# Two hi runs ahead of two lo runs: the order of products and of producers in a streamed encoder layer

### What does this kernel compute?

```python
u = rms_norm(h, norm_pre)
qa, ka, va, za, qg, kg, vg, zg, lr, ga, gg = split_cols(u @ w_in)
oa = attn_prompt(...)                       # banded attention with sinks
y_a = (oa * jax.nn.silu(za)) @ w_branch_attn
log_a = jax.nn.log_sigmoid((lr @ w_forget_up + b_forget)) / GLA_TAU
og, new_state = gla_mix(qg, kg, vg, log_a, state)
og = rms_norm(og, gla_norm)
y_g = (og * jax.nn.silu(zg)) @ w_branch_gla
merged = sigmoid(ga + b_gate[:D_MODEL]) * y_a + sigmoid(gg + b_gate[D_MODEL:]) * y_g
h = h + rms_norm(merged @ w_out, norm_post)
```

### What does the change do?

Four things change. TensorE does the hi products of both items of a tile first and the lo products of both behind them, and its waits for bf16 copies go to the lo products. ScalarE and VectorE put the steps between the two items of a tile, from behind the kv tiles on (for the first turn behind the first output tile, both items come after the steps, as before). In the start, the first four key products need no wk_lo, the low-rank products come one weight item later, the load of the low-rank weights goes from ScalarE's queue to SyncE's behind the first eight items, and the squares of the first four x items go from GpSimd to ScalarE. The sums of squares of the second group are multiplied one slot later.

```diff
-        STEPS_FIRST = (AT["out"] + 1,)
+        def items_before_steps(tau):
+            if tau == AT["out"] + 1:
+                return 0
+            n = len(ITEMS_OF.get(tau, ()))
+            return 1 if tau > AT["kv"] and n == 2 else n
...
+                        if (n, j) == (0, 0):
+                            pe.wait_ge(s_hi, ITEM["wk", 0] + 1)
+                            for k in range(2):
+                                for q, xt in enumerate((hi, lo)):
+                                    pe.matmul(bank[K_BANK[0]][:, :], xt[0][:, k], wk_hi[:, k], start=k == 0 and q == 0, stop=False)
+                            wait_item(pe, ITEM["wk", 0])
+                            for k in range(2):
+                                pe.matmul(bank[K_BANK[0]][:, :], hi[0][:, k], wk_lo[:, k], start=False, stop=False)
+                            continue
...
-            def own_products(out, i, h, ut, ub, first, last, last_k=None):
+            def hi_products(out, i, h, ut, first, last_k=None):
...
+            def lo_products(out, i, h, ut, ub, last):
...
                     if (name, j) == ("gk", 0):
                         pe.wait_ge(s_wlo, h + 1)
-                        pe.wait_ge(s_ub, h + 1)
+                    hi_products(bank[acc_bank(a)], i, h, u_own, h == 0)
...
-                    ins = own_products(bank[acc_bank(a)], i, h, u_own, u_b, h == 0, h == 1)
+                for h, i in enumerate(ITEMS_OF[s]):
+                    slot = HL[i] % NHL
+                    if (name, j) == ("gk", 0):
+                        pe.wait_ge(s_ub, h + 1)
+                    ins = lo_products(bank[acc_bank(a)], i, h, u_own, u_b, h == 1)
...
-                    own_products(bank[pair_bank(m) + 1 - h], i, h, ag, ag_b, True, True).then_inc(s_used, 1)
+                    hi_products(bank[pair_bank(m) + 1 - h], i, h, ag, True)
+                for h, i in enumerate(ITEMS_OF[s]):
+                    if m == 0:
+                        pe.wait_ge(s_agb, (1, 5)[h])
+                    lo_products(bank[pair_bank(m) + 1 - h], i, h, ag, ag_b, True).then_inc(s_used, 1)
...
+                if i in X_ITEMS[:4]:
+                    act.activation(flat(squares_place(i)[:]), raw[RAW_AT[i]][:], ACT.Square).then_inc(s_sq, 1)
...
             for tau in range(N_S + 2):
-                if tau in STEPS_FIRST:
-                    steps(tau - 1)
+                items = ITEMS_OF.get(tau, ())
+                first = items_before_steps(tau)
...
-                for i in ITEMS_OF.get(tau, ()):
+                for i in items[:first]:
                     lo_part(i)
...
-                if tau not in STEPS_FIRST:
-                    steps(tau - 1)
+                steps(tau - 1)
+                for i in items[first:]:
+                    lo_part(i)
```

More of the change, by code:

```diff
@@ L426, in _ @@
                     load(i)
+                    if i == len(START_BUFFERS) - 1:
+                        sp.dma_start(lr_raw[:], w_lr).then_inc(s_lrw, 16)
                 if s == 1:
@@ L496, in start @@
                         keys_of(n, j // 4, [2 * j % HK, 2 * j % HK + 1])
-                    if j % 4 == 3:
-                        if j == 3:
+                    if j in (4, 7):
+                        if j == 4:
                             pe.wait_ge(s_lrlo, 2)
                         for n in range(2):
-                            low_rank_of(n, j // 4).then_inc(s_used, 1)
+                            low_rank_of(n, j // 7).then_inc(s_used, 1)
                 pe.wait_ge(s_set, 2)
-                for n in range(2):
-                    squares_of(n)
+                squares_of(0)
             def prefix(n, h):
@@ L513, in prefix @@
                 keys_of(n, h, range(HK))
+                if (n, h) == (2, 0):
+                    squares_of(1)
                 if h == 0:
@@ L551, in own_products @@
                     if k == HK - 1 and last_k:
-                        for s in last_k:
-                            pe.wait_ge(s, KT)
-                    pe.matmul(out[:, 0:2 * OWN], hi[slot][:, k], flat(ut[:, h * HK + k]), start=first and k == 0, stop=False)
+                        pe.wait_ge(last_k, KT)
+                    ins = pe.matmul(out[:, 0:2 * OWN], hi[slot][:, k], flat(ut[:, h * HK + k]), start=first and k == 0, stop=False)
+                return ins
+            def lo_products(out, i, h, ut, ub, last):
+                slot = HL[i] % NHL
                 wait_item(pe, i)
@@ L590, in tile @@
                         pe.wait_ge(s_wlo, h + 1)
-                        pe.wait_ge(s_ub, h + 1)
+                    hi_products(bank[acc_bank(a)], i, h, u_own, h == 0)
                     if name == "kv":
-                        pe.wait_ge(s_hi, i + 1)
                         for k in range(HK):
@@ L596, in tile @@
                             pe.matmul(bank[2 + j % 2][:, 0:2 * OTH], hi[slot][:, k], flat(u_oth[:, kk]), start=kk == 0, stop=False)
-                    ins = own_products(bank[acc_bank(a)], i, h, u_own, u_b, h == 0, h == 1)
+                    if name == "gv":
+                        hd = slice(j // 2 * GLA_DK, j // 2 * GLA_DK + GLA_DK)
+                        out = bank[2 + j % 2][:, 0:2 * P].rearrange("p (a d) -> p a d", a=2)
+                        for k in range(HK):
+                            kk = h * HK + k
+                            pe.matmul(out, hi[slot][:, k], ku[:, :, kk, hd], start=kk == 0, stop=False)
+                for h, i in enumerate(ITEMS_OF[s]):
+                    slot = HL[i] % NHL
+                    if (name, j) == ("gk", 0):
+                        pe.wait_ge(s_ub, h + 1)
+                    ins = lo_products(bank[acc_bank(a)], i, h, u_own, u_b, h == 1)
                     if name == "kv":
@@ L604, in tile @@
                     if name == "gv":
-                        hd = slice(j // 2 * GLA_DK, j // 2 * GLA_DK + GLA_DK)
-                        out = bank[2 + j % 2][:, 0:2 * P].rearrange("p (a d) -> p a d", a=2)
                         if j == 0:
                             pe.wait_ge(s_kub, (2, 4)[h])
-                        for k in range(HK):
-                            kk = h * HK + k
-                            pe.matmul(out, hi[slot][:, k], ku[:, :, kk, hd], start=kk == 0, stop=False)
                         for k in range(HK):
@@ L642, in branch @@
                         pe.wait_ge(s_aglo, (1, 5)[h])
-                        pe.wait_ge(s_agb, (1, 5)[h])
                         if h == 0:
                             pe.wait_ge(s_ttr, UNITS_A)
-                    own_products(bank[pair_bank(m) + 1 - h], i, h, ag, ag_b, True, True).then_inc(s_used, 1)
+                    hi_products(bank[pair_bank(m) + 1 - h], i, h, ag, True)
[3 more added lines that the diff above has]
+                    lo_products(bank[pair_bank(m) + 1 - h], i, h, ag, ag_b, True).then_inc(s_used, 1)
             def output(m, s):
@@ L652, in output @@
                     ge(pe, s_opair, p - 1)
+                out = bank[pair_bank(p) + m % 2]
                 for h, i in enumerate(ITEMS_OF[s]):
@@ L655, in output @@
                         pe.wait_ge(s_mlo, (HK, KT - 1)[h])
-                        pe.wait_ge(s_mbf, (HK, KT - 1)[h])
-                    own_products(bank[pair_bank(p) + m % 2], i, h, mrg, mrg_b, h == 0, h == 1, (s_mlo, s_mbf) if m == 0 and h == 1 else None).then_inc(s_used, 1)
+                    hi_products(out, i, h, mrg, h == 0, s_mlo if m == 0 and h == 1 else None)
+                for h, i in enumerate(ITEMS_OF[s]):
+                    if m == 0:
+                        pe.wait_ge(s_mbf, (HK, KT)[h])
+                    lo_products(out, i, h, mrg, mrg_b, h == 1).then_inc(s_used, 1)
             def window_squares(w, n):
@@ L900, in _ @@
             act.dma_start(norm[:], norms).then_inc(s_norm, 16)
-            act.dma_start(lr_raw[:], w_lr).then_inc(s_lrw, 16)
             act.preload_act_table_set("natural_log_exp_and_others")
@@ L1113, in _ @@
             for tau in range(N_S + 3):
-                if tau in STEPS_FIRST:
-                    steps(tau - 1)
-                for i in ITEMS_OF.get(tau, ()):
+                items = ITEMS_OF.get(tau, ())
+                first = items_before_steps(tau)
+                for i in items[:first]:
                     hi_part(i)
                     if tau == AT["kv"] + 1:
-                        other_tokens_rounded(ITEMS_OF[tau].index(i))
-                    if i == 6:
+                        other_tokens_rounded(0)
+                        other_tokens_rounded(1)
+                    if i == 8:
                         lr_hi()
-                if tau not in STEPS_FIRST:
-                    steps(tau - 1)
+                steps(tau - 1)
+                for i in items[first:]:
+                    hi_part(i)
         @block.vector
@@ L1435, in _ @@
                     forget_min(PRE - 1, P, bank[3][:, :], la[:])
-                for i in ITEMS_OF.get(tau, ()):
+                for i in items[:first]:
                     lo_part(i)
```

(22 more changed lines are left out.)

### What did one profiled run look like?

One profiled execution on the slowest core, in us unless ns is written; L12 is line 12 of the kernel. 1 busy time (PEld: TensorE's weight loads), 2 busy tenths in 40 slices (PEclk: granted clock), 3 DMA queues, 4 the chain that ended last, 5 costly groups with the idle time before them and its releaser, 6 DMA issues.

```text
span 686.3 us, 13640 instructions; the slowest of 8 cores (678.4 to 686.3 us)
## 1 busy us (share of the span) xinstructions
PE 647.5 (94%) x5274; PEld 531.6 (77%) x5274; DVE 540.0 (79%) x766; ACT 413.9 (60%) x727; POOL 270.9 (39%) x239
## 2 busy tenths in 40 slices
PE   2999999999899999999999999899999999989994
PEld 1876777764344798999888998778788998878994
DVE  5978877854757548445999989999999978998895
ACT  5514343666456535444644458788788977776781
POOL 2335452202000024000134128988888424653653
PEclk9999999999999999999999999999999999999997
DMA  8741121436324576755754489777799898888981
GB/s 255 238 160 63 53 71 62 126 132 210 109 81 124 162 205 201 230 162 172 246 166 164 143 267 317 246 249 276 244 333 307 286 311 304 296 278 297 323 316 65
DMA packets 44080, 141.51 MB, mean 206 GB/s; under 512 B 5116, under 2 KB 9852, under 8 KB 43888
## 3 DMA queue, kind: packets, MB, share of 16 engines
q1 hardware_dynamic: 43728, 140.49, 63.1%
q10 hardware_dynamic: 288, 0.15, 0.1%
HBM read 137.80 MB, written 2.82 MB: 205 GB/s over the span
## 4 chain that ended last, share of the span: by engine, by line
PE 60%; POOL 16%; issue 10%; DVE 7%; ACT 3%; DMA 3%; SPq 1%; POOLq 0%; DVEq 0%; ACTq 0%
PE banks L555 19%; PE banks L560 9%; PE banks L471 9%; PE banks L632 7%; POOL s L1599 6%; POOL bias L1598 5%; POOL mb L1543 2%; PE banks L611 2%; DVE low L1140 2%; PE banks L596 2%; POOL yw L1539 2%; DMA raw<-in_x_slab 1%; PE banks L480 1%; DMA raw<-in_w_gk 1%; PE banks L614 1%
## 5 line engine op out<-in xcount | busy, mean ns | idle before, releaser
L1140 DVE TENSOR_TENSOR low<-raw,parts 128x1024 bf16<-128x1024 f32 (+1 forms) x232 | 294.4, 1292 | 71.1 <-ACT parts L917 69.2
L917 ACT ACTIVATE parts<-raw 128x1024 fp32r<-128x1024 f32 (+1 forms) x246 | 255.4, 1048 | 122.5 <-PE banks L560 45.8
L555 PE MATMUL banks<-u_own,parts 128*128 128x272 f32 x1216 | 190.3, 299 | 6.0 <-DVE za L1262 2.5
L555 PEld LDWEIGHTS banks<-u_own,parts 128*128 128x128 f32 x1216 | 160.8, 189 | 19.4 <-issue 6.4
L560 PE MATMUL banks<-u_b,low 128*128 128x136 bf16 x1216 | 98.3, 224 | 0.0
L471 PE MATMUL banks<-wk_hi,parts 128*128 128x512 f32 x224 | 75.3, 409 | 13.2 <-DVE wk_lo L1134 13.2
L560 PEld LDWEIGHTS banks<-u_b,low 128*128 128x128 bf16 x1216 | 71.3, 98 | 8.8
L632 PE MATMUL banks<-kd_hi,parts 128*128 128x512 f32 x112 | 65.4, 584 | 3.5 <-DVE ku L1251 3.0
L471 PEld LDWEIGHTS banks<-wk_hi,parts 128*128 128x128 f32 x224 | 43.2, 193 | 28.0 <-DVE wk_lo L1134 13.1
L1610 POOL TENSOR_TENSOR sq<-raw 128x1024 f32<-128x1024 f32 x14 | 32.9, 2353 | 65.9 <-DVE red L1146 44.5
L1599 POOL COPY s<-nsink 68x1 f32<-68x1 f32 x32 | 47.8, 1494 | 0.5
(11 more groups left out here) (216 smaller groups left out, 1008.4 us busy)
## 6 DMA issues: line engine op xcount, KB each, us to landing
raw<-in_w_tiles SPq DMA_DIRECT2D x216, 512.0 KB, 4.9
raw<-in_x_pre SPq DMA_DIRECT2D x14, 512.0 KB, 4.8
raw<-in_x_slab SPq DMA_DIRECT2D x16, 448.0 KB, 4.2
raw<-in_w_gk SPq DMA_DIRECT2D x8, 512.0 KB, 9.8
xu_oth<-in_x_oth SPq DMA_DIRECT2D x1, 1472.0 KB, 11.6
xu_own<-in_x_own SPq DMA_DIRECT2D x1, 1088.0 KB, 10.7
x_res<-in_x_own SPq DMA_DIRECT2D x1, 1088.0 KB, 9.2
out_y<-o_out SPq DMA_DIRECT2D x4, 272.0 KB, 2.2
```

Source lines behind the costliest of these rows:

```text
L555: pe.matmul(out[:, 0:2 * OWN], hi[slot][:, k], flat(ut[:, h * HK + k]), start=first and k == 0, stop=False)
L917: act.activation(flat(hi[slot][:])[:, 0:n], raw[RAW_AT[i]][:, 0:n], ACT.Copy).then_inc(s_hi, 1)
L1140: dve.tensor_tensor(flat(low_place)[:, 0:n], raw[RAW_AT[i]][:, 0:n], flat(hi[slot][:])[:, 0:n].bitcast(f32), ALU.subtract).then_inc(s_lo, 1)
```

### What were the times without the change?

| What | Before |
|---|---|
| time, median of 3 runs | 688.05 us (687.77 to 688.92) |
| profiled execution, time | 688.11 us |
| its span, slowest core (7) | 686.3 us |
| spans of the eight cores | 678.4 to 686.3 us |
| granted TensorE clock, by core | 0.991 to 0.996 |
| TensorE busy | 647.5 us (94%), 5274 matmuls |
| VectorE busy | 540.0 us (79%) |
| ScalarE busy | 413.9 us (60%) |
| GpSimd busy | 270.9 us (39%) |
| chain that ended last | TensorE 60%, GpSimd 16%, issue 10%, VectorE 7%, ScalarE 3%, DMA 3% |

### Faster or slower?

Faster: a run takes 0.77% less time than it did.

The changed kernel takes 682.73 us (median of 4 runs, 680.97 to 683.66) against 688.05 us: 5.3 us less, a ratio of 0.9923 with a 95% interval of 0.9903 to 0.9944. Some executions fall into a slower state of the chip, in which the cores of one die take longer; medians and ratios here leave these out. The profiled execution took 682.07 us, its slowest core 680.0 us.

The account below looks back on a forecast made before the run. TensorE was taken to bound the kernel from first product to last tile, with VectorE close behind. Terms of 8.6, 2 and 3 us sum to 13.6, less 2 for VectorE, giving 676.5 us, range 669 to 685.

Parts of the forecast that it names:

- TensorE bounds the kernel from its first product to the last tile: Whole kernel: TensorE busy 126.74 of 130 us in projections with attention, 60.39 of 65 in branch; VectorE close behind.
- The passage from lo to hi: Product order hi, hi, lo, lo: one passage of about 0.08 us fewer in each of 108 tiles, about 8.6 us.
- The start: First key products: TensorE waits 13.2 us for the first wk_lo; starts about 3 us earlier, 2 us counted.
- The steps between the items: Evictions on VectorE come forward by one lo part; 3 us of TensorE's 5.8 us wait for yb come back.
- the first one: The forecast's first term, the product order hi, hi, lo, lo: about 8.6 us of TensorE's own time.
- The other side: First item's slot released after three quarters of a tile: 0.2 us in 108 tiles, 21.6 us, 698 us; slower 0.08.

### Why was the prediction right in direction and wrong in size?

The forecast was 676.5 us, 11.6 less than before; measured were 682.73, 5.3 less. The direction was right, the size was over twice too large.

The main cause of the outcome: the change gains where TensorE sets the pace, and next to nothing where VectorE does. The front gives 2.0 us, the tiles from kv to the first score product give 4.0, and the 276.4 us from the first score product to the end became 276.6. In attention and branch, 204.7 us of these, VectorE makes two lo parts per tile and is the limit. When it made only half of each, the kernel before fell to 673.4 us and the changed one to 663.1, and what the change gains in attention and branch grew from 0.9 to 3.6 us. Output is another matter: TensorE sets the pace there, and its tiles did become shorter, from 3.08 to 3.01 us, 1.0 us in all; but the passage from branch to output and a fall of the clock cost 2.1, as a mean of the four cores (the last point below).

The step that failed is the premise that TensorE bounds the kernel from its first product to the last tile, so that VectorE, busy 93% in the projections, would hold back only 2 us. In attention and branch VectorE bounds it.

The branch tiles show it best. This is the timeline of the changed kernel, core 4:

```profile
565.38 0.43 DVE L1303 TENSOR_TENSOR yb<-banks,tmp 128x272 f32<-128x272 f32 x1
565.73 0.29 DVE L1434 TENSOR_TENSOR mrg<-mb,mrg 128x136 fp32r<-128x136 f32 x1
565.87 2.27 PE L572 MATMUL banks<-ag,parts 128*128 128x272 f32 x16 [0.52 <-DVE yb L1303]
565.89 0.78 POOL L1574 TENSOR_TENSOR yw<-yb,gate 128x272 f32<-128x272 f32 x1 [2.90 <-DVE yb L1303]
565.94 3.23 DVE L1176 TENSOR_TENSOR low<-raw,parts 128x1024 bf16<-128x1024 f32 x2
...
569.10 0.43 DVE L1303 TENSOR_TENSOR yb<-banks,tmp 128x272 f32<-128x272 f32 x1
```

VectorE goes round without a pause, in 3.72 us (565.38 to 569.10): one yb, which takes a branch result out of TensorE's banks, one mrg, which merges the two branches, and two lo parts. TensorE needs 3.02 us for the tile and waits the rest for yb. Whatever the order of its products, the pitch is VectorE's; before the change it was 3.7 us as well. With half lo parts it is TensorE's own, 3.08 us in the old order and 3.01 in the new one. In attention VectorE isn't at work throughout: ahead of its score operations it stands 8.4 us in 12 gaps for which the trace names no cause, the same before and after the change (1.4 us with half lo parts).

Point by point:

- **The passage from lo to hi.** Between a run of lo products and the next run of hi products TensorE loses time. The forecast counted 0.08 us for each of 108 tiles, 8.6 us in all, and let all but 2 us through. A passage measured 0.065 us, and 124 of them go, since each of the eight gv tiles loses three: about 8.1 us of TensorE's time. That is near the forecast by luck, as the size was too large and the count too small. What failed is the 2 us: with the products alone put back to the old order the kernel took 683.45 us, so the order is worth 0.7 us by the times, 1.4 by the ratios to the kernel before; by the stretches of the profiled cores it gives 3.2 us up to the first score product and loses 1.9 from there on. Of the 8.1 us about 7 did not come through.
- **The start.** The first key products no longer wait for the lo part of their weights; the first was to come about 3 us earlier and 2 us to remain. It comes 3.4 us earlier, and 2.0 us remain at the last slab. This was right.
- **The steps between the items.** With ScalarE's and VectorE's steps, the evictions among them, put between the two items of a tile, 3 us of the waits for yb were to come back. They didn't: the waits are 6.3 us, where they were 5.8. With the old order of products and the steps between the items, attention and branch are 2.6 us shorter than before, and the waits for yb come to 4.5 us. With the new order and the steps behind both items, attention and branch are 0.4 us longer than before; with both changed they are 0.9 us shorter. So adding this term to the first one failed too. The new order holds a tile's first slot longer, ScalarE gets to its next hi part later, and VectorE, which has no time to spare, stands idle for it. Letting ScalarE write a slot's hi part as soon as its hi products were done brought branch from 57.6 to 56.5 us. In attention it did nothing (146.2 to 146.1), and why the new order is 0.6 us longer there than the old one stays open.
- **The other side.** The slot that is freed later was named as the way to lose 21.6 us, 0.2 in each of 108 tiles. It is real, but in branch it costs 1.1 us in all, from its first tiles.
- **What the forecast did not have.** The passage from branch to output costs 1 us: the second half of the first output tile begins 3.97 us behind the start of the last branch product, where it was 2.92. With the steps put back behind both items it is 2.97, so the steps between the items cause it. Moving the second lo part of the first output tile ahead of the steps did not help (4.1 us): three lo parts then stood ahead of the last yb but one, where it was two before the change. So it is not the place of that lo part but that VectorE is a lo part behind. After the 2.0 us wait there, five of eight cores have a granted clock of 0.5, the lower of its two levels (1.2 of 2.4 GHz), for 3.4 us, and output is 1.1 to 1.5 us longer on them than on a core without it. That the wait is what lets the clock fall is argued, not shown.

The lo parts are dear in branch where GpSimd's operations yw and mb run beside them. This is VectorE's group of the changed kernel there on core 4 (count, busy us, mean ns), and a pair of lo parts of the same stretch on core 0, beside which GpSimd stood idle:

```profile
L1176 DVE TENSOR_TENSOR low<-raw,parts 128x1024 bf16<-128x1024 f32 x30 | 46.0, 1566 | 1.5 <-ACT parts L949 1.5
```

```profile
569.11 2.36 DVE L1176 TENSOR_TENSOR low<-raw,parts 128x1024 bf16<-128x1024 f32 x2 [0.51 <-ACT parts L949]
```

The pair takes 2.36 us there, and 3.23 beside yw and mb (at 565.94 us above); the mean over branch is 1.57 us for one. The Trainium skill, in "SBUF — State Buffer", section "SBUF: two separate sides", says that a VectorE operation with two inputs in SBUF and a GpSimd operation that reads SBUF lock each other out for a whole instruction. The trace agrees: the lo part that begins beside yw takes 1.80 us, and mb, begun beside a lo part, takes 1.34 us where it takes 0.48 without one. That the lock is all of the difference isn't shown, as no run took GpSimd's work away. An estimate from these rows: with pairs of 2.36 us VectorE's round would be about 2.85 us, and TensorE's 3.02 the limit.

### What carries over to other kernels?

Read the limit of each stretch by itself before adding up savings. Here VectorE was 93% busy and in a loop with TensorE, and in attention and branch it let through next to nothing of what was saved on TensorE. Two changes that free and hold the same buffers are not a sum: here steps between the items alone gave 2.6 us in attention and branch, and with the new order 0.9. A test for the limit is cheap: halve the suspect's work with everything else left in place, and see whether the change under study begins to pay.

### What was not expected of the hardware?

- The second fp32r product of a run behind bf16 products starts 0.21 us after the first, where later ones start 0.125 apart, while the first starts only 0.03 us behind the last bf16 product, where bf16 products stand 0.06 apart (single products of the changed kernel, core 0, from 561.8 us). That is most of the 0.065 us of a passage.
- Waits of TensorE in a busy stretch were followed on many cores by a granted clock of 0.5 for 3.4 us: on five of eight cores behind the 2.0 us wait at the passage from branch to output, on five of eight behind a 2.9 us wait for the first gq eviction with the steps put back behind both items, and on four of eight where the passage to output had waits of 1.6 and 1.0 us, as both lo parts of its first tile came ahead of the steps (on one of these for 6.8 us). With the steps put back, one core's clock fell behind a wait of 1.0 us at that passage. Behind one wait of 1.5 us there, with the products put back to the old order, no clock fell.
